# First products, first copies, states and norms at the seams of a two-layer decoder kernel

## The diff under test

- Group 0, layer 0, tile 0: the value products `za` of two chunks run as a part of their own, then each gate product `zg`, and only then is the weight of `zg` waited for. Tile 1 now also has two chunks in its first round, and all its squares are taken right behind the gates of tile 0.
- GpSimd waits, before it loads the third `za` weight of a layer, for the copies of chunk 0 to land.
- The state rows of chunks 0 and 1 (convolution) and 7 and 6 (pooling) go to a buffer of their own, `sfirst`, while the layer before is in its feed-forward, and are placed into `aext` in its down stage. In group 1 SyncE issues all copies of chunk 0.
- Group 0's final norm of its last tile is applied in pairs of chunks inside group 1's first layer. In the last down stage tile 1's last sums are taken during chunk 5, and the last tile's root goes to another buffer.
- The sums of the norm ahead for group 1 are spread over the down products.

```diff
 def first_chunks(G, l, t):
-    return (0, 1) if t.idx == 0 and (G.first or l > 0) else (0,)
+    return (0, 1) if (t.idx == 0 and (G.first or l > 0)) or (G.first and l == 0) else (0,)
...
+AHEAD_SUMS = ((0, 10), (0, 13), (0, 16), (0, 19), (0, 21), (1, 2), (1, 5), (1, 7))
+def rstd_of(K, kind, G, t):
+    return K.wsum[0] if (kind, G.last, t.idx) == ("fin", True, G.end) else K.f[1]
...
-                for kc in range(8):
-                    pe.wait_ge(S["hn"], ("n1", g, l, t.idx, kc))
-                    for b, nm, w, c in four:
...
+                apart = (g, l, t.idx) == (0, 0, 0)
+                for part in ([four[0::2], [four[1]], [four[3]]] if apart else [four]):
+                    if apart and part[0][1] == "zg":
+                        weight("zg", g, l, 0)
+                    for kc in range(8):
+                        pe.wait_ge(S["hn"], ("n1", g, l, t.idx, kc))
+                        for b, nm, w, c in part:
...
-                    while kc == 8 and pend and t.idx < 2:
+                    for t2 in GROUPS[g + 1].tiles if ahead else []:
+                        if (u - ahead_unit(t2), kc) in AHEAD_SUMS:
+                            norm_sum("n1", GROUPS[g + 1], 0, AHEAD_SUMS.index((u - ahead_unit(t2), kc)), t2)
+                    while kc == 8 and pend and (t.idx < 2 or (kind, d) == ("fin", 5)):
                         norm_sum(*pend.pop(0))
...
-        if rss:
+        if rss and rstd_of(K, kind, G, t) is K.f[1]:
...
-                    for c in range(3):
+                    for c in range(NCH):
                         act.wait_ge(K.xpart[1][c // 2], 0)
                         square_x("n1", G, l, c, G.tiles[1])
+                        if c in (1, 2):
+                            pooled(8 - c, t)
+                    root("n1", G, l, G.tiles[1])
...
-            act.wait_ge(S["fha"], (g, l, 0))
-            if G.has_s:
-                act.wait_ge(S["fsa"], (g, l, 0))
-            act.wait_ge(S["glu"], (g, l, 0, G.end))
-            shifted(nc.scalar, S["rina"], (g, l), K, G, 0, (2, 3))
+            if not G.has_s:
+                act.wait_ge(S["fha"], (g, l, 0))
+                act.wait_ge(S["glu"], (g, l, 0, G.end))
+                shifted(nc.scalar, S["rina"], (g, l), K, G, 0, (2, 3))
...
+                if l == 0 and g > 0 and c - 2 < 4:
+                    B = GROUPS[g - 1]
+                    norm_part("fin", B, 0, B.tiles[-1], (2 * c - 4, 2 * c - 3))
...
+                if u == 8 and (l + 1 < DEPTH or not G.last) and nG.has_s:
+                    for c in (0, 1):
+                        past_samples(nG, cl, K.aext[c], 30, K.sfirst[...], "fsa", (nG.idx, cl, c), (S["stfc"], cl))
-            if kind == "fin":
+            if kind == "fin" and G.last:
                 norm(kind, G, nl, G.tiles[-1])
...
-        if (kind, q) == ("za", 1) and GROUPS[g].has_s:
-            (wait for the last down product; load sconv and spool, all chunks)
+        if (kind, q) == ("za", 2):
+            if GROUPS[g].has_s:
+                (wait for the last down product; load spool chunks 0 to 5, sconv chunks 2 to 7)
+            pool.wait_ge(K.rin[0], (g, l, 0))
+            if not GROUPS[g].has_s:
+                pool.wait_ge(S["rina"], (g, l))
+        if kind == "dn" and q == 0 and tag[4] == 0:
+            (if the next layer has samples: wait for the last "cv" product; load sfirst)
...
-                shifted(nc.sync, K.rin[c % 2], (g, l, c), K, G, c, (0, 1) if c == 0 else (0, 1, 2, 3))
+                shifted(nc.sync, K.rin[c % 2], (g, l, c), K, G, c, (0, 1) if c == 0 and not G.has_s else (0, 1, 2, 3))
```

More of the change, by code:

```diff
@@ L193, in __init__ @@
         self.lnB = sb("lnB", [128, MAXT], F32)
-        self.lnrest = sb("lnrest", [128, 4 * awid - 4 * MAXT])
+        self.sfirst = sb("sfirst", [128, 4 * awid - 4 * MAXT])
         with ExitStack() as six:
@@ L207, in __init__ @@
         dma = lambda n: Sig(es.enter_context(nc.semaphore(n)), n, was.get(n), 16)
-        for n in [f"wload{i}" for i in range(NSLOT)] + [f"xpart{t}{k}" for t in range(2) for k in range(4)] + ["pin", "rin0", "rin1", "rina", "xin0", "xin1", "xin2", "yout0", "yout1", "yout2", "yold0", "yold1", "xnew0", "xnew1", "cin0", "cin1", "fin0", "fin1", "pout0", "pout1", "xain", "stin", "sfin", "mout", "fout", "scopy"]:
+        for n in [f"wload{i}" for i in range(NSLOT)] + [f"xpart{t}{k}" for t in range(2) for k in range(4)] + ["pin", "rin0", "rin1", "rina", "xin0", "xin1", "xin2", "yout0", "yout1", "yout2", "yold0", "yold1", "xnew0", "xnew1", "cin0", "cin1", "fin0", "fin1", "pout0", "pout1", "xain", "stin", "stfc", "stfp", "sfin", "mout", "fout", "scopy"]:
             self.s[n] = dma(n)
@@ L459, in pooled_first @@
                     freed[b] = (S["zx"], i)
-            wa, wg = weight("za", g, l, 0), weight("zg", g, l, 0)
+            wa = weight("za", g, l, 0)
+            wg = K.wslot[K.wi[("zg", g, l, 0)] % NSLOT] if (g, l) == (0, 0) else weight("zg", g, l, 0)
             for t in G.tiles:
@@ L465, in pe_program @@
                         for c in first_chunks(G, l, t) for nm, w in (("za", wa), ("zg", wg))]
-                for kc in range(8):
-                    pe.wait_ge(S["hn"], ("n1", g, l, t.idx, kc))
-                    for b, nm, w, c in four:
[L469 to L476, removed]
+                apart = (g, l, t.idx) == (0, 0, 0)
[5 more added lines that the diff above has]
+                        for b, nm, w, c in part:
+                            ins = nc.tensor.matmul(K.bank[b][:, 0:t.n], lhsT=w[:, kc, 128 * c:128 * (c + 1)], rhs=K.h[:, kc, t.lo:t.lo + t.n],
+                                                   start=(kc == 0), stop=(kc == 7))
+                            if kc == 7:
+                                ins.then_inc(S[nm].hit((g, l, c, t.idx)), 1)
+                        for _ in range(2):
+                            if kc > 2 and pend:
+                                norm_sum(*pend.pop(0))
                 while pend:
@@ L503, in conv @@
                     pe.wait_ge(K.rin[c % 2], (g, l, c))
-                    if c == 0:
+                    if c == 0 and not G.has_s:
                         pe.wait_ge(S["rina"], (g, l))
@@ L672, in pe_program @@
                     pend.append((kind, G, nl, d, t))
[L673 to L677, removed]
             pend += [(kind, G, nl, c, t) for t in G.tiles[2:] for c in range(NCH)]
@@ L730, in root @@
             act.wait_ge(S["cso"], (G.idx, l, G.end, NCH - 1))
-        nc.scalar.activation(out=K.f[1][:, 0:t.n], in_=K.f[0][:, 0:t.n], func=AF.Exp, scale=-0.5).then_inc(S["rs"].hit(i), 1)
+        nc.scalar.activation(out=rstd_of(K, kind, G, t)[:, 0:t.n], in_=K.f[0][:, 0:t.n], func=AF.Exp, scale=-0.5).then_inc(S["rs"].hit(i), 1)
         rss.append(i)
@@ L784, in act_program @@
             for t in G.tiles:
-                if (g, l) == (0, 0):
-                    for c in range(3 * t.idx, NCH):
+                if (g, l, t.idx) == (0, 0, 0):
+                    for c in range(NCH):
                         act.wait_ge(K.xpart[t.idx][c // 2], 0)
@@ L799, in act_program @@
                         root("n1", G, l, t2)
-                if t not in second_tiles(G, l):
+                if t not in second_tiles(G, l) and (g, l, t.idx) != (0, 0, 0):
                     for p in (7, 6):
                         pooled(p, t)
-            act.wait_ge(S["fha"], (g, l, 0))
-            if G.has_s:
-                act.wait_ge(S["fsa"], (g, l, 0))
-            act.wait_ge(S["glu"], (g, l, 0, G.end))
-            shifted(nc.scalar, S["rina"], (g, l), K, G, 0, (2, 3))
+            if not G.has_s:
+                act.wait_ge(S["fha"], (g, l, 0))
+                act.wait_ge(S["glu"], (g, l, 0, G.end))
+                shifted(nc.scalar, S["rina"], (g, l), K, G, 0, (2, 3))
             for t in second_tiles(G, l):
@@ L946, in act_program @@
                             square(("n1", g + 1, 0, t2.idx, c), src, t2.n, "sq")
-                        root("n1", GROUPS[g + 1], 0, t2)
                 if t.idx < 2:
@@ L950, in act_program @@
                     square_x(kind, G, nl, d, t)
+                    for t2 in GROUPS[g + 1].tiles if l + 1 == DEPTH and not G.last else []:
+                        if u == ahead_unit(t2):
+                            root("n1", GROUPS[g + 1], 0, t2)
                     if d == NCH - 1:
@@ L970, in norm_chunk @@
         sig, key = ("yf", (G.idx, t.idx, c)) if kind == "fin" else ("hn", i + (c,))
-        out, rstd = x if kind == "fin" else K.h[:, c, t.lo:t.lo + t.n], K.f[1][:, 0:t.n]
+        out, rstd = x if kind == "fin" else K.h[:, c, t.lo:t.lo + t.n], rstd_of(K, kind, G, t)[:, 0:t.n]
         if kind == "n2" and len(t.segs) > 1:
@@ L993, in past, with past_samples @@
         ins.then_inc(S[sig].hit(key), 1)
-    def past_samples(G, l, buf, H, state, sig, key):
-        dve.wait_ge(S["stin"], ("p", l))
+    def past_samples(G, l, buf, H, state, sig, key, landed):
+        dve.wait_ge(*landed)
```

(43 more changed lines are left out.)

## The computation

```python
def layer(x, prev_conv, prev_pool, prev_ffn, ...):
    h = rmsnorm(x, norm1_g)
    z = h @ w_in                                    # D -> 5D: za, zg, zp, gate_a, gate_b
    a = za * sigmoid(zg)
    a, new_conv = causal_dwconv(a, prev_conv, conv_dw)      # width 31, needs 30 earlier rows
    a = silu(layernorm(a + conv_b, ln_g, ln_b)) @ w_conv_out
    p, new_pool = multiscale_pool(zp, prev_pool, pos0)      # windows 2/4/8/16, 15 earlier rows
    p = einsum(p by groups, w_pool) * pool_scale
    x = x + (sigmoid(gate_a) * a + sigmoid(gate_b) * p) @ w_out
    up, new_ffn = causal_dwconv(rmsnorm(x, norm2_g) @ w_up, prev_ffn, ffn_dw)  # width 3
    return x + (gelu(g) * v) @ w_down, new_conv, new_pool, new_ffn

# two layers, then rmsnorm(x, final_g); for prompts (empty state) and samples (given state)
# D 1024, F 2816, 16 meta + 2048 prompt tokens, 8 x 128 sample rows over the chip
```

## Where the time went without the edit

| | |
|---|---|
| time, median of 3 runs | 2165.88 us |
| profiled execution: time, span | 2165.33 us, 2164.3 us |
| TensorE (PE) busy | 2081.5 us, 96% |
| VectorE (DVE), ScalarE (ACT), GpSimd (POOL) busy | 58%, 42%, 18% |
| chain that ended last | PE 90%, DMA 2%, ACT 2%, DVE 2%, issue 2% |
| `shift<-aext` copies, issue to landing | 2.3 and 3.1 us (medians of the page's two groups) |

### Profiler output for the unedited kernel

The page is one execution under the profiler, slowest core; times in us unless marked ns, Lnnn a source line. Parts: engine busy times, 40 slices in busy tenths (PEclk is TensorE's granted clock), DMA queues, the critical chain, the costliest instruction groups (busy, mean ns, idle before and its releaser), DMA issues.

```text
span 2164.3 us, 39811 instructions; the slowest of 8 cores (2156.1 to 2164.3 us)
## 1 busy us (share of the span) xinstructions
PE 2081.5 (96%) x13440; PEld 1018.2 (47%) x13440; DVE 1265.9 (58%) x2360; ACT 899.9 (42%) x1775; POOL 392.7 (18%) x529
## 2 busy tenths in 40 slices
PE   5999999999999999998998999999989999999996
PEld 2444444444444444434554555555545545455553
DVE  3547487723637487724655558784156474688813
ACT  3236255512235255432337335553133472455512
POOL 1000034410000034400000003442000000144410
PEclk9999999999999999999999999999999999999998
DMA  7853544445654534456886333333377534243344
GB/s 146 188 103 71 81 75 79 76 71 112 159 104 72 91 72 79 77 128 123 200 188 146 78 51 68 69 70 75 57 159 163 124 65 79 40 72 66 57 84 91
DMA packets 81318, 211.44 MB, mean 98 GB/s; under 512 B 16256, under 2 KB 31360, under 8 KB 80768
## 3 DMA queue, kind: packets, MB, share of 16 engines
q0 software_dynamic: 38880, 133.71, 35.8%
q1 hardware_dynamic: 36352, 64.03, 11.4%
q10 hardware_dynamic: 5888, 11.16, 1.8%
HBM read 284.79 MB, written 16.78 MB: 139 GB/s over the span
## 4 chain that ended last, share of the span: by engine, by line
PE 90%; DMA 2%; ACT 2%; DVE 2%; issue 2%; ACTq 1%; DVEq 0%; POOL 0%; SPq 0%; POOLq 0%
PE bank L438 34%; PE bank L618 31%; PE bank L665 15%; PE bank L509 6%; PE bank L469 2%; PE bank L427 2%; ACTq L694 1%; DMA shift<-aext 1%; PE bank L520 1%; DMA spool<-state_pool 1%; PE bank L523 1%; DMA wslot<-w_in 0%; ACT sq L710 0%; DVE h L974 0%; ACT sg L741 0%
## 5 line engine op out<-in xcount | busy, mean ns | idle before, releaser
L618 PE MATMUL bank<-h,wslot 128*128 128x512 bf16 x2816 | 617.8, 379 | 5.1 <-DVE x L1256 4.6
L438 PE MATMUL bank<-h,wslot 128*128 128x510 bf16 (+1 forms) x2992 | 591.9, 351 | 11.2 <-DVE aext L1051 8.7
L618 PEld LDWEIGHTS bank<-h,wslot 128*128 128x128 bf16 x2816 | 271.8, 98 | 329.3 <-issue 8.6
L438 PEld LDWEIGHTS bank<-h,wslot 128*128 128x128 bf16 x2992 | 272.6, 98 | 303.8 <-issue 28.3
L1280 DVE SCALAR_TENSOR_TENSOR accg<-bank,fw,accg 128x510 f32<-128x510 f32 (+1 forms) x440 | 293.8, 668 | 102.1 <-ACT accg L926 102.0
L665 PE MATMUL bank<-act,wslot 128*128 128x510 bf16 (+1 forms) x1760 | 336.8, 348 | 0.0
L1365 POOL TENSOR_TENSOR act<-acc,gl 128x510 bf16<-128x510 f32 (+1 forms) x220 | 246.5, 1121 | 400.2 <-ACT gl L908 352.8
L1280 DVE SCALAR_TENSOR_TENSOR acc<-bank,fw,acc 128x510 f32<-128x510 f32 (+1 forms) x440 | 292.7, 665 | 11.7 <-ACT acc L926 11.4
L741 ACT ACTIVATE sg<-bank 128x510 f32<-128x510 f32 (+1 forms) x240 | 126.6, 533 | 322.4 <-PE bank L438 211.5
L710 ACT ACTIVATE sq<-x 128x510 bf16<-128x510 f32 (+1 forms) x184 | 100.1, 560 | 365.3 <-DVE x L1302 259.4
L665 PEld LDWEIGHTS bank<-act,wslot 128*128 128x128 bf16 x1760 | 160.7, 98 | 159.7
(11 more groups left out here) (96 smaller groups left out, 1566.9 us busy)
## 6 DMA issues: line engine op xcount, KB each, us to landing
wslot<-w_up POOLq DMA_DIRECT2D x88, 512.0 KB, 6.5
wslot<-w_in POOLq DMA_DIRECT2D x80, 512.0 KB, 7.5
shift<-aext SPq DMA_DIRECT2D x240, 105.1 KB, 2.3
wslot<-w_down POOLq DMA_DIRECT2D x32, 512.0 KB, 6.8
shift<-aext SPq DMA_DIRECT2D x240, 65.6 KB, 3.1
wslot<-w_conv_out POOLq DMA_DIRECT2D x16, 512.0 KB, 8.1
wslot<-w_out POOLq DMA_DIRECT2D x16, 512.0 KB, 7.1
wslot<-w_down POOLq DMA_DIRECT2D x16, 384.0 KB, 9.1
```

What stands on the lines that cost most here:

```text
L438: ins = nc.tensor.matmul(K.bank[b][:, 0:t.n], lhsT=w[:, kc, 128 * cc:128 * (cc + 1)], rhs=src[:, kc, t.lo:t.lo + t.n], start=(kc == 0), st ...
L618: return nc.tensor.matmul(K.bank[b][:, 0:2 + t.n if one else 10 * NWIN], lhsT=w[:, kc, 128 * cc:128 * (cc + 1)], rhs=rhs, start=(kc == 0), ...
```

## On the chip

Change in run time: -0.57%.

The changed kernel takes 2154.35 us, median of 5 runs, against 2165.88 us: 11.5 us less, a ratio of 0.9943 with a 95% interval of 0.9929 to 0.9957. It is faster, but by a third of the 32 us forecast, and outside the range of 2122 to 2148 us. Medians count all runs; ratios, intervals and ranges of runs leave out those in which the cores of a die ran longer at a lower clock.

What follows compares the result with a forecast made beforehand. The prediction took TensorE to bound the kernel, with only its idle time at the seams and the low clock after it to be won. Its terms, 8 + 4 + 14 + 6 = 32 us, gave 2134 us, range 2122 to 2148 us.

Steps and rivals of the forecast that it cites:

- The start of group 0: Group 0's start: value products fill the gate-weight wait (some 4 us), 3 us at tile 1's norm, 3 us from copies; about 8 us.
- With the weights held, the wait of 4.2 us goes: 4 us.: Layer 0 to 1 of group 0: holding weights removes the convolution's wait for a copy slowed beside weight loads; 4 us.
- The seams into group 1: Both seams into group 1's layers: 8.7 us waits for gated rows go, 4 us from clock, 2 us from spread sums; 14 us.
- The end: Last tile's Exp, 6.6 us behind tile 1's Exp, held by tile 1's norm, which now comes earlier; 6 us.
- The way to a slower time that was named: Held weights, queued behind state loads, come late; TensorE waits some 12 us in each of four layers, 48 us: 2182 us.

## Review

### Why the prediction was wrong

The main cause of the small gain: the change holds back three weight loads per layer until chunk 0's shifted copies have landed, and in group 0 these loads then fall on the stretch in which the old states, 1856 KB, are copied from HBM to HBM. Weights, old states and the shifted copies of chunks 1 and 2 fill the DMA engines together, and TensorE waits for copies there, 4.5 and 5.8 us in the first layer and 5.2 us in the second on the profiled core, with a low clock behind the waits. It is shown by four kernels: with the hold and the old states as they were, 2154.35 us; with the old states moved behind chunk 7, 2142.39 us; without the hold, 2151.64 us; with neither, 2150.41 us. Moving the old states wins 12.0 us with the hold and 1.2 us without it, and on the kernel before next to nothing (2164.89 against 2165.53 us). So neither part is the cause by itself; together they are. Without the hold the gain is small for another reason: TensorE then waits for chunk 0's copies instead, 8.1 us on the profiled core, which is what the hold was to save.

Two views of the kernel before bear on the points below. The first is its window from 57 to 70 us, with clock, DMA share and GB/s at the end; the second a piece of the chain that ended last, at the seam between the groups (start us, us, what):

```profile
57.00:70.00 13.00, 9.34 (x91) 4.16 (x89) 7.92 (x17) 3.34 (x6) 0.00 (x0) 1.00 0.96 235
```

```profile
1001.60 12.49 DMA spool<-state_pool
```

Point by point, by the median of the cores:

- The start of group 0 was priced at 8 us. TensorE did reach the first convolution 6.8 us sooner, though not all in the way forecast: the wait for the gate weight fell from 6.2 to 2.8 us, the one for tile 1's norm stayed at 3.8 us, and most of the gain hangs on the hold. Without it the first convolution came 0.9 us sooner; with the hold alone, 4.9 us. By chunk 3 TensorE was 5.2 us behind the kernel before: 12.0 us given back.
- "With the weights held, the wait of 4.2 us goes: 4 us." This is the step that failed: the sum has what the hold takes off the first copies, and puts what the held loads do to the next ones at nothing. The wait went, and 3.1 us were won at chunk 0 of group 0's second layer; but 12.0 us in the first layer and 5.2 us in the second were lost by chunk 3, 17 us in all. The trace of before showed how little room there was: the DMA engines were busy 0.96 of the stretch from 57 to 70 us, in part with the three weights themselves, issued at 51 to 56 us, and the old states followed at 70 us. The hold alone on the kernel before won 4.9 us at chunk 0, lost 7.5 us by chunk 3, and ended at 2166.93 us, no gain.
- The seams into group 1 were priced at 14 us. They won 14.5 and 4.6 us, more than forecast. In the kernel before, the chain that ended last went through a load of state rows of 12.49 us at the first of them. In the changed kernel this load is not in the chain, and TensorE's waits for gated rows at the two seams, 4.7 and 3.8 us, fell to 0 and 0.6 us on the profiled cores. No run took the states, ScalarE's issuing and the spread sums apart. The 4.6 us hang on the hold: without it the second seam won nothing (13.4 us ahead on both sides of it), and TensorE waited 5.4 to 8.3 us there on the eight cores.
- In group 1's second layer 4.4 us were lost again between chunks 0 and 3. Group 1 has no old states to copy, and with these moved away in group 0 the loss there is the same, 4.6 us; without the hold it is 2.1 us. The chain there runs through SyncE, which alone now issues all sixteen copies of chunk 0 (10.4 us in the trace) before chunk 1's sixteen, from 1591.6 to 1614.6 us, and then through the last copy, 8.2 us. Whether sharing the issuing would win it back no run here shows.
- The end was priced at 6 us; 5.0 us came. The last tile's Exp starts 2.8 us behind the last down product instead of 7.8 us, and no longer waits for tile 1's norm. The distance of the two Exp, by which it was priced, only went from 6.6 to 5.3 us, as both come sooner.
- The gains thus sum to 34 us against 32 forecast; that they agree so well is partly chance, as more came at group 1 and less elsewhere, and much of it through the hold. The missing term is the 22 us given back, 17 of them in group 0. With the old states out of the way the kernel takes 2142.39 us, inside the range given for the change but 8 us above its 2134 us.
- The way to a slower time that was named, held weights that come late for TensorE, did not occur: the only wait for a weight left is the 2.8 us of the first one. The hold hurt through what it delayed, not through the weights.

The Trainium skill, page "DMA: Bandwidth & Descriptors", section "Rules for kernel authors", says that spreading transfers over issuing engines brings no bandwidth, as all run on the same sixteen DMA engines and interleave. The trace agrees: the 1408 KB copy of the old states took 16.8 us issued by SyncE and 16.8 us issued by ScalarE. The kernel with ScalarE issuing them took 2162.27 us.

### What to carry to other kernels

When a transfer is held back so that another one lands sooner, look in the trace for what else travels in the stretch it is moved to, and count the DMA engines' share there; a hold that was worth 8.0 us with the bulk moved away was worth nothing (2154.35 us with it, 2151.64 without, their intervals overlapping) with 1856 KB of bulk copies in its way. Bulk copies that nothing waits for belong where the DMA engines have room, not behind the first chunk that is ready. A gain at a seam is only earned once the next few steps behind it are seen to keep their pace, so compare the start of the same product before and after, some steps further on, and not the waits at the seam alone.

### What was not expected of the hardware

Moving the old states from SyncE's queue to ScalarE's made the shifted copies later, not sooner: their median time to landing between 40 and 110 us rose from 10.1 to 17.9 us, while the 1408 KB copy took 16.8 us in both. The old states were also issued 6.4 us earlier, in the midst of chunk 1's copies. Those issued ahead of the old states took 2.0 us (median), those behind them 21.7 us, in another queue than the bulk; in the changed kernel the sixteen copies right behind the bulk, in its own queue, took 21.2 us. The Trainium skill, page "DMA: Bandwidth & Descriptors", section "Queues, rings and completion order", says that each DMA engine takes turns between the queues that have work. No gain from such turns shows in these figures: a small copy issued behind the bulk was as late in a queue of its own.

A wait costs more than its length. In the kernel in which ScalarE issued the old states, the granted clock was 0.50, the lower of the two levels (1.2 GHz), from 80 to 90 us, after TensorE had been busy 2.25 us of the ten before, and 0.83 over the next ten:

```profile
70.00:80.00 10.00, 2.25 (x11) 0.80 (x9) 0.00 (x0) 0.60 (x1) 1.06 (x2) 0.82 0.88 159
80.00:90.00 10.00, 2.35 (x24) 1.08 (x28) 2.12 (x5) 0.00 (x0) 0.00 (x0) 0.50 1.04 224
90.00:100.00 10.00, 10.00 (x72) 4.30 (x65) 8.03 (x17) 2.97 (x5) 0.53 (x1) 0.83 0.58 125
```

On the profiled core of the changed kernel, the way from chunk 0 to chunk 3 of group 0's first layer took 58.1 us, on that of the kernel before 43.3 us. Of the 14.8 us, 10.3 are waits for copies; 4.4 are the two convolutions right behind them, which took 5.31 and 6.36 us instead of 3.62, at a granted clock of 0.68 from 77.5 to 82.8 us and 0.56 from 99.4 to 105.8 us.
